# Samples' recurrent states loaded during the prompt's chunks, and the first diagonal products made at their end

## The chip, the cores and the metric

The kernel runs on one core of one Trainium2 chip. The metric is the device time of one launch in microseconds; the kernel before took 2115.5 us (median of 3 runs, 2113.93 to 2122.37 us). Engines are named as in the profile: PE (matrix products), DVE (vector), ACT (scalar), POOL (GpSimd), SP (issues the DMAs).

## The reference

The program is one inference step of a two-layer decoder trunk for a prompt of 512 tokens and 8 samples of one token each. Layer 0 mixes pooling and sparse attention; layer 1 is an RWKV-7 time mixer with 16 heads of 64. After each layer stands an MLP tail. The change lies in layer 1, in the recurrence:

```python
def wkv7_scan(s0, r, w, k, v, kk, a):
    def step(S, inp):
        r_t, w_t, k_t, v_t, kk_t, a_t = inp
        sa = jnp.einsum('nhij,nhj->nhi', S, -kk_t)
        S = S * w_t[:, :, None, :] + sa[..., None] * (kk_t * a_t)[:, :, None, :] + v_t[..., None] * k_t[:, :, None, :]
        return S, jnp.einsum('nhij,nhj->nhi', S, r_t)
```

For the prompt it runs over 512 steps from a zero state. For the 8 samples it is one step each from a given state, `state_wkv` (8 samples x 16 heads x 64 x 64 floats, 2 MB), and the new state is an output.

## The kernel before

Everything of layer 1 lies with channels on the 128 partitions: a tensor such as K, V, L, A or N_ is 128 x 8 x 520, where 8 is `KC` (channel groups of 128, two heads each) and 520 is `T`, the 512 prompt tokens and then the 8 samples. R is the tile `full`. `layer1` runs five blocks one after another: `mix_and_project`, `rates`, `chunks`, `sample_state`, `output`. A block gives each engine its own instruction list; between two blocks all five engines wait for one another, so no engine starts on the next block before the last one of them is through, and SP is through only when the stores it waits for have landed.

`chunks` runs the prompt's recurrence in 8 chunks of 64 tokens (`NCH`, `CH`). Per chunk DVE makes scaled sources from A and K (`tilde_sources`) and scaled targets from N_ and R (`tilde_targets`, which then counts `til_ready` up); PE forms score matrices, an inverse is built level by level by PE, ACT, DVE and POOL in turns, and at the end the state S (here the prompt's, 128 x 512) is updated by DVE (`new_state`, L2371 and L2373). POOL masks score matrices (L2291) and copies one half of a matrix (L2298). After the last chunk the state is turned on PE (L2227), copied by ACT and stored by SP (L2079, `out_wkv_p`), and SP waits for that store.

`sample_state` then does the samples' step. A vector that varies along a state's key index has to be the same on 64 partitions. It is spread in three steps, for each vector v of the five (N_, L, A, K, R) and each sample s of the eight:

1. POOL multiplies the doubled identity `ident2` with the vector's column, which gives a tile `dg[s]` with the vector on its diagonals (L2453, 128 x 512, 40 instructions).
2. PE multiplies `headones` with `dg[s]` into PSUM bank s (L2437, 40 products).
3. DVE uses bank s: for v = 0 a product with the state and a reduction (L2468, L2469), for v = 1 the decay (L2471), for v = 2 and 3 a product with a row factor and an addition to the state (L2474, L2476), for v = 4 a product and a reduction again (L2478, L2479).

The order is fixed by three counters. PE waits for `dg_ready` (the diagonal tile is there) and, from v = 1 on, for `spread_read` (DVE has read bank s of the vector before). POOL waits, from v = 1 on, for `spread` of the vector before (PE has read `dg[s]`). DVE waits for `spread` of its own vector. POOL and DVE also wait at first for `stage_in`, which SP's two loads raise: `ident2` again (L2422) and all states in one load of 2 MB into `Ss` (L2423, 128 x 4096, whole partitions contiguous). SP then loads three weight units (L217), waits for the end of v = 3 (`out_ready`), stores `Ss` in one transfer (L2426) and waits until it has landed. ACT makes the decay of the samples by one exponential at the block's start (L2442).

## Time and profile before

| | |
|---|---|
| median of 3 runs | 2115.5 us |
| span of the profiled execution | 2114.7 us |
| PE busy | 1926.9 us (91%) |
| DVE busy | 846.0 us (40%) |
| POOL busy | 706.4 us (33%) |
| ACT busy | 656.2 us (31%) |
| packets on the hardware DMA queue | 54218, 181.14 MB, 25.4% of 16 engines |

The profiled execution's own time is its span, 2114.7 us from the first to the last instruction, 0.8 us below the median. The page's busy shares are means over the whole span; the change touches a short part of it, from about 1226 us (the first chunk) to about 1549 us (the end of `sample_state`), so the stretch has to be read by itself. Times of rows are microseconds from the span's start. In rows of a timeline a bracket at the end says how long the engine was idle before and what ended that.

### The profile page before, as it was taken

The page shows a single profiled execution, that of the slowest core. Times are in us where ns is not written, and L with a number is a line of the kernel's source. Part 1 is how long each engine was busy: PE and PEld are TensorE (multiplying, and loading weights), DVE is VectorE, ACT ScalarE, POOL GpSimd, SP SyncE. Part 2 cuts the span into 40 slices and gives each one's busy share as a digit, 9 for nine tenths or more (in the row PEclk, how much of TensorE's full clock was granted, in tenths as well). Part 3 has the DMA queues.
Part 4 walks back from the last instruction along what each step waited for, and adds up shares of the span by engine and source line. Part 5 has one row for each costly group of instructions (what it writes and reads, how often), then busy time and mean ns, then how long its engine had stood idle before and what let it go on. Part 6 is the DMA issues. An engine that isn't in the chain of part 4 may idle for free. (4 is left out here: it accounts for less than half of the span.)

```text
span 2114.7 us, 50213 instructions
## 1 busy us (share of the span) xinstructions
PE 1926.9 (91%) x22747; PEld 1773.4 (84%) x22747; DVE 846.0 (40%) x1169; ACT 656.2 (31%) x1036; POOL 706.4 (33%) x314
## 2 busy tenths in 40 slices
PE   6998796999999999996999989997746999999998
PEld 5995574668999999996899779997235999999998
DVE  2004256864440042236331155652877542033242
ACT  3212244764431233222243232221012332133221
POOL 2320001653434344332143143331821434333332
PEclk9996898999999999998999679999877999999999
DMA  7201982253353222222220000001111232222310
GB/s 207 85 1 56 343 282 62 62 159 123 110 196 132 92 87 94 100 80 53 60 93 29 8 7 4 4 4 48 61 50 39 81 110 88 93 88 93 100 61 41
DMA packets 54432, 184.35 MB, mean 87 GB/s; under 512 B 17287, under 2 KB 28451, under 8 KB 40011
## 3 DMA queue, kind: packets, MB, share of 16 engines
q1 hardware_dynamic: 54218, 181.14, 25.4%
q8 instruction: 179, 2.93, 0.6%
q14 instruction: 35, 0.28, 0.0%
HBM read 173.26 MB, written 16.25 MB: 90 GB/s over the span
## 5 line engine op out<-in xcount | busy, mean ns | idle before, releaser
L324 POOL TENSOR_TENSOR ws_t<-ring,ws_t 128x2048 fp32r<-128x2048 f32 x80 | 368.1, 4601 | 596.5 <-ACT ws_t L297 596.5
L253 PE MATMUL P<-hidh,ws_t 128*128 128x260 f32 x2688 | 436.0, 284 | 10.3 <-DVE hidl L337 10.3
L253 PE MATMUL P<-uh,ws_t 128*128 128x260 f32 x2560 | 416.7, 284 | 6.5 <-DVE ul L393 6.5
L253 PEld LDWEIGHTS P<-hidh,ws_t 128*128 128x128 f32 x2688 | 371.7, 190 | 11.1 <-issue 11.1
L253 PEld LDWEIGHTS P<-uh,ws_t 128*128 128x128 f32 x2560 | 353.9, 189 | 7.8 <-DVE ul L393 7.3
L253 PE MATMUL P<-hidl,ws_t 128*128 128x260 f32 x1344 | 271.7, 284 | 0.0
L253 PE MATMUL P<-ul,ws_t 128*128 128x260 f32 x1280 | 258.2, 283 | 0.0
L297 ACT ACTIVATE ws_t<-ring 128x2048 fp32r<-128x2048 f32 x80 | 152.8, 1910 | 286.4 <-PE P L253 286.4
L253 PEld LDWEIGHTS P<-hidl,ws_t 128*128 128x128 f32 x1344 | 208.0, 189 | 0.0
L253 PEld LDWEIGHTS P<-ul,ws_t 128*128 128x128 f32 x1280 | 197.3, 189 | 0.0
L552 DVE TENSOR_TENSOR h<-h,P 128x520 f32<-128x520 f32 x48 | 33.4, 696 | 337.4 <-PE P L253 337.4
L1559 POOL TENSOR_SCALAR S_<-S_,st_ 128x512 f32<-128x512 f32 (+3 forms) x72 | 81.3, 1144 | 184.5 <-DVE st_ L1604 184.5
L575 DVE SCALAR_TENSOR_TENSOR act<-P,rstd 128x520 f32<-128x520 f32 x64 | 44.7, 698 | 213.6 <-PE P L253 212.2
L253 PE MATMUL P<-xmh,ws_mix 128*128 128x260 f32 x768 | 126.6, 285 | 2.0 <-ACT tg L1828 2.0
L253 PE MATMUL P<-xh_in,ws_in 128*128 128x260 f32 x640 | 105.0, 286 | 8.4 <-DVE xl_in L337 8.4
L2291 POOL TENSOR_TENSOR ring<-G,twa 128x512 f32<-128x512 f32 x48 | 68.4, 1425 | 132.3 <-DVE ring L2360 90.9
L253 PEld LDWEIGHTS P<-xmh,ws_mix 128*128 128x128 f32 x768 | 106.5, 188 | 3.1 <-issue 2.6
L524 ACT ACTIVATE sqr<-act 128x520 f32<-128x520 f32 x64 | 40.8, 638 | 217.8 <-DVE act L575 217.8
L324 POOL TENSOR_TENSOR ws_mix<-ring,ws_mix 128x2048 fp32r<-128x2048 f32 x12 | 55.9, 4662 | 147.0 <-ACT ws_mix L297 147.0
L337 DVE TENSOR_TENSOR hidl<-sqr,hidh 128x520 fp32r<-128x520 f32 x64 | 101.3, 1582 | 4.1 <-ACT hidh L333 4.1
L253 PEld LDWEIGHTS P<-xh_in,ws_in 128*128 128x128 f32 x640 | 89.3, 191 | 9.2 <-issue 8.4
L253 PE MATMUL P<-xml,ws_mix 128*128 128x260 f32 x384 | 77.2, 282 | 0.0
(353 smaller groups left out, 2994.4 us busy)
## 6 DMA issues: line engine op xcount, KB each, us to landing
ring<-in_weights SPq DMA_DIRECT2D x104, 1024.0 KB, 5.0
ring<-in_rows SPq DMA_DIRECT2D x32, 384.0 KB, 4.7
raw<-in_rows SPq DMA_DIRECT2D x32, 384.0 KB, 4.8
ring<-in_cv_slc SPq DMA_DIRECT2D x64, 128.0 KB, 2.3
full<-in_win_k SPq DMA_DIRECT2D x8, 512.0 KB, 4.0
ring<-in_win_v SPq DMA_DIRECT2D x8, 512.0 KB, 4.4
out_win_k<-in_win_k SPq DMA_DIRECT2D x8, 512.0 KB, 6.0
out_win_v<-in_win_v SPq DMA_DIRECT2D x8, 512.0 KB, 6.6
```

The costliest lines, as they stand in the source:

```text
L253: mm = pe.matmul(P[:, n // 2 % 2 * 4 + 2 * m + hf, 0:HT], w, xs[:, i * nk + k, hf * HT:(hf + 1) * HT], start=first_k and w is wh and xs is xh,
L297: act.activation(ws[:, u % 2, 0, :], ring[:, u % RING, :], ACT.Copy).then_inc(whead_ready, 1)
L324: pool.tensor_tensor(ws[:, u % 2, 1, :], ring[:, u % RING, :], ws[:, u % 2, 0, :].bitcast(F32), ALU.subtract).then_inc(wsplit_ready, 1)
L337: dve.tensor_tensor(dst, src, xh.bitcast(F32), ALU.subtract).then_inc(xsplit_ready, 1)
L524: act.activation(sqr[:, m % 2, :], act_[:, m % 2, :], ACT.Square).then_inc(hid_squared, 1)
L552: dve.tensor_tensor(hv, hv, tile(t + m), ALU.add).then_inc(tile_free, 1)
L575: dve.scalar_tensor_tensor(out=halves(act_[:, m % 2, :]), in0=tile(t + m), scalar=0.0, in1=halves(rstd[:, :]), op0=ALU.max, op1=ALU.mult)\
L1559: mm = pool.tensor_scalar(x, x, st[:, w % SB, 4 + j:5 + j], None, ALU.mult)
L2291: pool.tensor_tensor(XL[:, e % 2, :, :], G[:, c % 2, 0, :, 0, :], level[:, lv, :].unsqueeze(1).to_broadcast([128, KC, CH]), ALU.mult).then ...
```

## The change

The key columns of A are read for the last time per chunk by `tilde_sources`, so the 64 columns of chunk c are free once `til_ready` stands at c + 1. After the change, in order of the program:

- SP loads the state of sample c into A's columns of chunk c as soon as they are free: 8 loads of 256 KB in place of one of 2 MB (new L2085). In SBUF a partition's share of one load is 8 pieces of 64 floats, 520 floats apart; in DRAM it is 2 KB in one piece. `ident2` is kept from before instead of being loaded again.
- The decay's exponential is issued by ACT inside `chunks` (new L2277), after the exponentials of chunk 1.
- The 8 diagonal products of the first vector (N_) are made by POOL at the end of its list in `chunks` (new L2314), into the used-up columns of N_ itself, with no wait ahead of them.
- `sample_state` has no loads of its own but the weights. POOL starts there with the second vector (L) and waits for PE from the third on. PE reads the first vector's tiles from N_. DVE works on the states where they lie in A.
- The store of the samples' states is 8 transfers out of A (new L2437) in place of one.

On POOL, from its last copy of a masked matrix to the end of `sample_state`, before:

```order
L2298 COPY ring<-ring 128x8x32
L2073 UNCONDITIONAL_BRANCH
L2445 UNCONDITIONAL_BRANCH
L2453 TENSOR_TENSOR dg<-ident,N_ 128x512 x8
L2453 TENSOR_TENSOR dg<-ident,L 128x512 x8
L2453 TENSOR_TENSOR dg<-ident,A 128x512 x8
L2453 TENSOR_TENSOR dg<-ident,K 128x512 x8
L2453 TENSOR_TENSOR dg<-ident,full 128x512 x8
L2419 UNCONDITIONAL_BRANCH
```

and after (the branches stand where a block ends and the next begins):

```order
L2310 COPY ring<-ring 128x8x32
L2314 TENSOR_TENSOR N_<-ident,N_ 128x8x64 x8
L2078 UNCONDITIONAL_BRANCH
L2452 UNCONDITIONAL_BRANCH
L2459 TENSOR_TENSOR dg<-ident,L 128x512 x8
L2459 TENSOR_TENSOR dg<-ident,A 128x512 x8
L2459 TENSOR_TENSOR dg<-ident,K 128x512 x8
L2459 TENSOR_TENSOR dg<-ident,full 128x512 x8
L2431 UNCONDITIONAL_BRANCH
```

The 8 instructions on N_ have moved ahead of the boundary between the blocks; 32 instead of 40 are left behind it.

On SP, its whole lists of `chunks` and `sample_state`, before:

```order
L2077 DMA twa<-in_tri 128x128
L2077 DMA twa<-in_level 128x384
L2079 DMA out_wkv_p<-rstd 128x512
L2073 UNCONDITIONAL_BRANCH
L2420 UNCONDITIONAL_BRANCH
L2422 DMA ident<-in_ident 128x64
L2423 DMA Ss<-in_state_wkv 128x4096
L217 DMA ring<-in_weights 128x2048 x3
L2426 DMA out_wkv_s<-Ss 128x4096
```

and after:

```order
L2082 DMA twa<-in_tri 128x128
L2082 DMA twa<-in_level 128x384
L2085 DMA A<-in_state_wkv 128x8x64 x8
L2089 DMA out_wkv_p<-rstd 128x512
L2078 UNCONDITIONAL_BRANCH
L2432 UNCONDITIONAL_BRANCH
L217 DMA ring<-in_weights 128x2048 x3
L2437 DMA out_wkv_s<-A 128x8x64 x8
```

The load has moved up into `chunks`, ahead of the store of the prompt's state; both the load and the store now come in eight pieces.

```diff
--- before.py
+++ after.py
@@ -1688,8 +1688,13 @@
                     kk_root = sem("kk_root")
                     mix_and_project(R, K, V, L, N_, twa, tg, wa2, inv, kk_root)
                     A = sb(c1, "A", [128, KC, T])
+                    ident2 = sb(c1, "ident2", [128, 64])
+                    dec_ready = sem("dec_ready")
+                    dg_ready = sem("dg_ready")
+                    rows_landed = sem("rows_landed")
                     with ExitStack() as c2:
-                        start = {"ident2": sb(c2, "ident2", [128, 64]),
+                        start = {"ident2": ident2, "dec_ready": dec_ready, "dg_ready": dg_ready,
+                                 "rows_landed": rows_landed,
                                  "restart": sb(c2, "restart", [128, KC, CH + 1]),
                                  "E": sb(c2, "E", [128, 2, KC, CH + 1]),
                                  "Y": sb(c2, "Y", [128, 5, 2, 4, CH]),
@@ -1697,7 +1702,7 @@
                         start.update((n, sem("w_" + n)) for n in ("ls_ready", "ep_done", "em_done", "s_ready", "y_zero"))
                         rates(R, K, L, A, N_, twa, wa2, inv, kk_root, start)
                         chunks(R, K, V, L, A, N_, twa, start)
-                    sample_state(R, K, V, L, A, N_)
+                    sample_state(R, K, V, L, A, N_, ident2, dec_ready, dg_ready, rows_landed)
                     output(R, K, V, L, A, tg)
 
         def mix_and_project(R, K, V, xn, xx, twa, tg, wa2, inv, kk_root):
@@ -2075,6 +2080,11 @@
                     def _(sp):
                         for dst, src in ((tri, "tri"), (level, "level")):
                             sp.dma_start(dst, a[src]).then_inc(stage_in, 16)
+                        for c in range(NCH):
+                            sp.wait_ge(til_ready, c + 1)
+                            sp.dma_start(A[:, :, c * CH:(c + 1) * CH], a["state_wkv"][:, c, :, :])\
+                              .then_inc(start["rows_landed"], 16)
+                        sp.wait_ge(start["rows_landed"], 16 * NCH)
                         sp.wait_ge(x_ready, NCH + 1)
                         sp.dma_start(o["wkv_p"], X[:, :, :]).then_inc(stores, 16)
                         sp.wait_ge(stores, state["stores"])
@@ -2264,6 +2274,8 @@
                             act.activation(L[:, :, c * CH:(c + 1) * CH], by_n(4), ACT.Copy).then_inc(o_read, 1)
 
                         exps(1)
+                        act.activation(L[:, :, SEQ:T], L[:, :, SEQ:T], ACT.Exp, scale=-math.exp(-0.5))\
+                           .then_inc(start["dec_ready"], 1)
                         copies(0)
                         for c in range(NCH + 1):
                             for lv in range(LEV + 1):
@@ -2298,6 +2310,11 @@
                             pool.tensor_copy(Uf[:, :, 0:32].rearrange("p (h n) t -> p h n t", h=2),
                                              TU[:, :, 256:512].rearrange("p h (n t) -> p h n t", n=4)[:, :, :, 0:32])\
                                 .then_inc(uf_ready, 1)
+                        for c in range(NCH):
+                            pool.tensor_tensor(N_[:, :, c * CH:(c + 1) * CH],
+                                               ident2[:, :].unsqueeze(1).to_broadcast([128, KC, CH]),
+                                               N_[:, :, SEQ + c:SEQ + c + 1].to_broadcast([128, KC, CH]),
+                                               ALU.mult).then_inc(start["dg_ready"], 1)
 
                     @block.vector
                     def _(dve):
@@ -2397,33 +2414,27 @@
                             if c + 2 < NCH:
                                 decays(dve, step, c + 2, L, start)
 
-        def sample_state(R, K, V, L, A, N_):
+        def sample_state(R, K, V, L, A, N_, ident2, dec_ready, dg_ready, rows_landed):
 
 
 
             with ExitStack() as ctx:
-                ident2 = sb(ctx, "ident3", [128, 64])
-                S = sb(ctx, "Ss", [128, NS, KC, HD])
+                S = lambda s: A[:, :, s * HD:(s + 1) * HD]
                 dg = sb(ctx, "dg", [128, NS, KC, HD])
                 tmp = sb(ctx, "tmp", [128, NS, KC, HD])
                 sa = sb(ctx, "sa", [128, NS, KC])
-                dg_ready = sem("dg_ready")
                 spread = sem("spread")
                 spread_read = sem("spread_read")
                 out_ready = sem("out_ready")
-                dec_ready = sem("dec_ready")
-                state["stage"] += 32
-                landed = state["stage"]
-                state["stores"] += 16
+                state["stores"] += 16 * NS
                 VECS = 5
                 with nc.Block(no_gpsimd_drain=True) as block:
                     @block.sync
                     def _(sp):
-                        sp.dma_start(ident2[:, :], a["ident2"]).then_inc(stage_in, 16)
-                        sp.dma_start(S[:, :, :, :], a["state_wkv"]).then_inc(stage_in, 16)
                         stream_weights(sp, U_WO + RING)
                         sp.wait_ge(out_ready, 1)
-                        sp.dma_start(o["wkv_s"], S[:, :, :, :]).then_inc(stores, 16)
+                        for s in range(NS):
+                            sp.dma_start(o["wkv_s"][:, s, :, :], S(s)).then_inc(stores, 16)
                         sp.wait_ge(stores, state["stores"])
 
                     @block.tensor
@@ -2434,21 +2445,16 @@
                                 pe.wait_ge(dg_ready, n + 1)
                                 if v:
                                     pe.wait_ge(spread_read, n - NS + 1)
-                                pe.matmul(P[:, s, :], headones[:, :], dg[:, s, :, :].rearrange("p n j -> p (n j)"),
+                                x = dg[:, s, :, :] if v else N_[:, :, s * HD:(s + 1) * HD]
+                                pe.matmul(P[:, s, :].rearrange("p (n j) -> p n j", n=KC), headones[:, :], x,
                                           start=True, stop=True).then_inc(spread, 1)
-
-                    @block.scalar
-                    def _(act):
-                        act.activation(L[:, :, SEQ:T], L[:, :, SEQ:T], ACT.Exp, scale=-math.exp(-0.5))\
-                           .then_inc(dec_ready, 1)
 
                     @block.gpsimd
                     def _(pool):
-                        pool.wait_ge(stage_in, landed)
                         pool.wait_ge(dec_ready, 1)
-                        for v, x in enumerate((N_, L, A, K, R)):
+                        for v, x in ((1, L), (2, A), (3, K), (4, R)):
                             for s in range(NS):
-                                if v:
+                                if v > 1:
                                     pool.wait_ge(spread, NS * (v - 1) + s + 1)
                                 pool.tensor_tensor(dg[:, s, :, :],
                                                    ident2[:, :].unsqueeze(1).to_broadcast([128, KC, HD]),
@@ -2458,12 +2464,12 @@
                     @block.vector
                     def _(dve):
                         step = Chain(dve, dve_step, "dve")
-                        dve.wait_ge(stage_in, landed)
+                        dve.wait_ge(rows_landed, 16 * NS)
                         ps = lambda s: P[:, s, :].rearrange("p (n j) -> p n j", n=KC)
                         for v in range(VECS):
                             for s in range(NS):
                                 dve.wait_ge(spread, NS * v + s + 1)
-                                x, y = S[:, s, :, :], tmp[:, s, :, :]
+                                x, y = S(s), tmp[:, s, :, :]
                                 if v == 0:
                                     step(dve.tensor_tensor(y, x, ps(s), ALU.mult))
                                     mm = dve.tensor_reduce(sa[:, s, :], y, AX.X, ALU.add, negate=True)
```

## Rows read from the trace of the kernel before

**Rows 1.** Stretch, us; busy PE, PEld, DVE, ACT, POOL; clock, DMA share, GB/s.

```profile
1226.00:1470.00 244.00, 234.74 (x7200) 232.85 (x7200) 130.10 (x237) 58.47 (x142) 71.33 (x57) 0.96 0.02 5
1473.00:1549.00 76.00, 43.11 (x80) 14.71 (x80) 60.70 (x73) 0.26 (x1) 44.30 (x40) 0.81 0.25 97
```

**Rows 2.** Timeline of SP, both blocks' end: start, us, engine, line, operation.

```profile
1470.74 0.34 SPq L2079 DMA_DIRECT2D out_wkv_p<-rstd  x1
1473.24 0.33 SPq L2422 DMA_DIRECT2D ident<-in_ident  x1
1473.62 0.44 SPq L2423 DMA_DIRECT2D Ss<-in_state_wkv  x1
...
1536.90 0.34 SPq L2426 DMA_DIRECT2D out_wkv_s<-Ss  x1
1549.28 0.33 SPq L2511 DMA_DIRECT2D g<-in_rwkv_g  x1
```

**Rows 3.** Timeline of POOL, the same stretch.

```profile
1456.27 0.40 POOL L2298 COPY ring<-ring 128x256 f32<-128x256 f32 x1 [1.76 <-DVE ring L2360]
1481.86 8.16 POOL L2453 TENSOR_TENSOR dg<-ident,N_ 128x512 f32<-128x512 f32 x8 [25.19 <-DMA Ss<-in_state_wkv]
...
1506.23 8.16 POOL L2453 TENSOR_TENSOR dg<-ident,K 128x512 f32<-128x512 f32 x8
1517.21 11.79 POOL L2453 TENSOR_TENSOR dg<-ident,full 128x512 f32<-128x512 f32 x8 [2.83 <-PE P L2437]
```

**Rows 4.** Timeline of DVE, the same stretch.

```profile
1468.18 0.69 DVE L2373 TENSOR_TENSOR S<-S,Eend 128x512 f32<-128x512 f32 x1
1485.16 0.69 DVE L2468 TENSOR_TENSOR tmp<-Ss,P 128x512 f32<-128x512 f32 x1 [16.29 <-PE P L2437]
...
1502.73 0.69 DVE L2474 TENSOR_TENSOR tmp<-P,sa 128x512 f32<-128x512 f32 x1
1503.46 11.48 DVE L2476 TENSOR_TENSOR Ss<-Ss,tmp 128x512 f32<-128x512 f32 x1
...
1548.49 0.23 DVE L2484 COPY L<-sa 128x64 f32<-128x64 f32 x1
```

**Rows 5.** Timeline of PE's weight loads in `sample_state`.

```profile
1482.97 0.50 PEld L2437 LDWEIGHTS P<-dg,headones 128*128 128x128 f32 x2 [13.03 <-POOL dg L2453]
...
1487.99 0.19 PEld L2437 LDWEIGHTS P<-dg,headones 128*128 128x128 f32 x1 [0.26 <-issue]
...
1492.29 0.19 PEld L2437 LDWEIGHTS P<-dg,headones 128*128 128x128 f32 x1 [0.24 <-issue]
```

**Rows 6.** Clock by stretch, columns as in rows 1.

```profile
1472.00:1474.00 2.00, 0.00 (x0) 0.00 (x0) 0.00 (x0) 0.26 (x1) 0.00 (x0) 0.50 0.13 48
...
1488.00:1490.00 2.00, 2.00 (x6) 0.94 (x5) 1.90 (x4) 0.00 (x0) 2.00 (x3) 1.00 0.03 12
```

**Rows 7.** POOL's masks in `chunks`: ns min/median/max, first and last start.

```profile
L2291 POOL TENSOR_TENSOR ring<-G,twa x48: 1263/1275/1732, 1233.9 to 1453.2; 128x512 f32<-128x512 f32 x48
```

**Rows 8.** ACT's first copy in `chunks`.

```profile
1236.84 0.60 ACT L2246 ACTIVATE ring<-P 128x512 f32<-128x512 f32 x1 [4.43 <-PE P L2107]
```

**Rows 9.** DVE's last operation of `tilde_targets`, times as in rows 7.

```profile
L2321 DVE TENSOR_TENSOR AR<-full,E x8: 682/1760/1762, 1228.5 to 1420.8; 128x512 f32<-128x512 f32 x8
```

**Rows 10.** DMA packets from 976.5 to 978.0 us, while L1750 loads.

```profile
DMA packets 1413, 0.36 MB, mean 238 GB/s; under 512 B 1413, under 2 KB 1413, under 8 KB 1413
```

**Rows 11.** Issue of L1750, ns min/median/max, 128 x 8 x 64 floats.

```profile
L1750 SPq DMA_DIRECT2D V<-in_rwkv_w x1: 633/633/633, 974.8 to 974.8; - x1
```

**Rows 12.** Stores: issues, KB each, us from issue to landing.

```profile
out_wkv_s<-Ss SPq DMA_DIRECT2D x1, 2048.0 KB, 6.3
out_wkv_p<-rstd SPq DMA_DIRECT2D x1, 256.0 KB, 2.0
...
out_shift<-L SPq DMA_DIRECT2D x1, 36.0 KB, 7.9
```

**Rows 13.** DMA packets from 1003.5 to 1004.5 us, while L1752 stores `out_shift`.

```profile
DMA packets 1040, 0.04 MB, mean 37 GB/s; under 512 B 1040, under 2 KB 1040, under 8 KB 1040
```

## The prediction

> **What bounds the kernel now.** I read the sums by stretch first. While the prompt's chunks run, PE is busy for 234.7 of 244 us and the DMA engines for 2% of it. In the 76 us of the samples' step no engine is busy throughout (PE 43.1, DVE 60.7, POOL 44.3 us), so it is a chain of waits [rows 1]. The chain of waits on the page follows only the last 23% of the span and does not reach this place; I built the chain here from the timelines of SP, POOL, DVE and PE.
>
> SP shows where the blocks part. The store of the prompt's state is issued at 1470.74, the next block's first issue comes at 1473.24, the big load at 1473.62, and the block after starts at 1549.28 [rows 2]. I call 1473.24 the mark and count from it. POOL's bracket says that it waited for the load `Ss` before its first diagonal product at 1481.86, mark + 8.6 [rows 3]. DVE's first product comes at 1485.16, mark + 11.9, released by PE; its last instruction ends at 1548.72, mark + 75.5 [rows 4]. The next block starts 0.56 us after it, so the end of DVE is what the step waits for; the store of the states, issued at 1536.90, lands after 6.3 us at 1543.2 and is early by 5.5 us [rows 2, 4, 12].
>
> One row in between decides most of the working: the first L2476 takes 11.48 us, 1503.46 to 1514.94, against 0.69 us for its kind elsewhere (L2373) [rows 4]. It reads two tiles of SBUF. POOL meanwhile finishes the products of A and makes the 8 of K in one piece, 1506.23 to 1514.39, and DVE is through 0.55 us after POOL's last one [rows 3, 4]. DVE's product L2468, with one operand in PSUM, takes 0.69 us beside a busy POOL [rows 3, 4]. So I read: a DVE instruction with two SBUF operands does not get in while POOL issues back to back; it ends when POOL has to wait. POOL stops there because its next product (R, v = 4) needs PE's v = 3, which needs DVE. Up to that place the path is therefore POOL's, not DVE's: 32 products, 1481.86 to 1514.39, 1.016 us each.
>
> **The part ahead of the mark.** Added to the chunks: (a) POOL's 8 products of N_ follow its last copy, which ends at 1456.67. At 1.016 us each they end at 1464.8; at 1.27 us, the median of its masks, at 1466.9 [rows 3, 7]. The only DVE operation with two SBUF operands behind them is L2373 at 1468.18 [rows 4]. I take nothing; if each took the 1.73 us of the slowest mask they would end at 1470.5 and cost up to 2.3 us. (b) The exponential, 0.26 us on ACT by the stretch in which it stands now [rows 6], goes into a wait of 4.43 us before ACT's first copy [rows 8]: nothing. (c) Eight loads of 256 KB. What is queued behind them on SP is only the store of the prompt's state. The last one is released when the last `tilde_targets` ends, at about 1422.6, 48 us before that store [rows 2, 9], and a load of this shape moves at 238 GB/s, 1.1 us each [rows 10]. PE gets its instructions through the same engines, which are 2% busy; I take nothing, with a bound of 2 us for fetches behind 1.1 us of packets. The mark stays where it is.
>
> **From the mark to DVE's long instruction.** Gone are the wait for 2 MB, the second `ident2`, and 8 of POOL's 40 products. PE has all the tiles of v = 0 at the mark. Its first product let DVE start 2.19 us after its start (1482.97 to 1485.16) [rows 4, 5], so DVE starts at mark + 2.2 instead of mark + 11.9. From there to its first L2476 it needs the same 18.3 us (1485.16 to 1503.46): it arrives at mark + 20.5.
>
> POOL starts with L at the mark and is through at 8 x 1.016 = mark + 8.1. The first product of A then needs PE's ninth product. Before, PE loads 18 times for nine products (two passes each): the eighth load is at 1487.99, the eighteenth at 1492.29, ten steps of 0.43, and the ninth product ends about 0.86 later, 10.2 us after PE's start [rows 5]. The first loads lie further apart because the clock is granted at 0.50, 1.2 GHz, after PE's idle time; at 1488 it is back at 2.4 GHz [rows 6]. At the mark the clock is at 0.50 too (1472 to 1474) [rows 6], so I keep 10.2. POOL therefore waits 2.1 us, starts with A at mark + 10.3, and makes A and K in one piece, 16 x 1.016 = 16.3: mark + 26.6. Is it fed? PE is one product per 0.86 us, faster than 1.016, and DVE has read v = 1 by mark + 19.8, before K's later products need it: yes. DVE's L2476 ends 0.55 later, mark + 27.1. Before it ended at mark + 41.7 (1514.94). The gain is 14.6 us: 9.7 from the earlier start of DVE, 4.9 because its blocked instruction lasts 6.6 instead of 11.5 us.
>
> The Trainium skill, SBUF, "Who interferes with whom", has the same two parties (a DVE instruction with two SBUF inputs and a GpSimd one that reads SBUF) but says that the second waits until the first instruction finishes. By that the wait would be one product of POOL. The row of 11.48 us against 1.06 us for a product speaks against it; what it would make of the time stands below as a rival.
>
> **From there to the end.** 1514.94 to 1536.90 for the rest of v = 2 and v = 3, 11.82 more for v = 4, all paced by DVE: unchanged 33.8 us. So v = 3 ends at mark + 49.1, DVE at mark + 60.9, and the next block starts 14.6 us earlier, if the store is not later than DVE.
>
> **The store is what is late next.** It leaves in 8 transfers of 128 x 8 pieces of 256 B, 8192 pieces instead of 128 long rows, in the 11.8 us of v = 4. Before it had 5.5 us to spare. The trace has loads of this piece but no store of it. SP's issue of such a load takes 0.63 us [rows 11], 8 of them some 5.4 us, less than the data. The 2.10 MB at the load's 238 GB/s [rows 10] take 8.8 us; with the whole 2.0 us of a small store with long rows, `out_wkv_p`, around them [rows 12] it lands after 10.8 us: hidden by 1.0 us. Lower end: the old 6.3 us [rows 12]. Upper end: the only store of small pieces is `out_shift`, 36 B each, 1040 packets (1024 of data), 7.9 us to landing against 2.0 us for `out_wkv_p` [rows 12, 13]. Its packets are all taken up within one microsecond, so what costs is the writing at the far end, 5.9 us per 1024; eight times that and 2.0 is 49 us. I take 10.8, since 256 B is the loads' size and those 36 B pieces lie against one another in DRAM, while these do not share a line.
>
> The Trainium skill speaks against this edit: DMA: Bandwidth & Descriptors, "Specifications", wants 512 B or more per transfer for full rate and says that below it the engine reads, modifies and writes. No store of this piece in the trace shows it, and loads do not tell; what a double movement would cost is rival (1).
>
> **Sum.** 14.6 us less, with nothing added: 2114.7 - 14.6 = 2100.1 for the profiled span, which lies 0.8 below the median, so 2100.9.
>
> **Rivals.**
> (1) The store is moderately late. For it: every piece is small, and writes cost more than reads where `out_shift` shows it. Against it: the loads' rate. If each byte is moved twice, data take 17.6 us, landing 19.6; that is 7.8 beyond v = 4, the gain falls to 6.8: 2108.7. It costs anything only from 11.8 us on.
> (2) The other side: the store pays per piece what `out_shift` pays. 49 us from mark + 49.1 ends at mark + 98, 37 after DVE; net 22.6 us slower, 2138. It decides against the change from a landing time of 11.8 + 14.6 = 26.4 us on. Against it: adjacent 36 B pieces, as said.
> (3) DVE's long instruction does not shorten, because what blocks it is not POOL's run but something of its own length (11.5 us from its arrival at mark + 20.5: mark + 32.0). Gain 9.7: 2105.8. Against it: its end follows POOL's end by 0.55 us.
> (4) DVE gets in after one product of POOL: it would end at about mark + 22.2 (1.06 + 0.69 after its arrival), gain 19.5, 2096.0, with the store still hidden. That is the rule of the Trainium skill named above, SBUF. Or PE runs at full clock from the mark: nine products in 7.8 us, POOL never waits, K ends at mark + 24.4, gain 16.8: 2098.7.
> (5) It does not do what it says: the work moved into the chunks costs there what it gives (POOL's products against L2373, instruction fetches behind the loads, 2.3 and 2 us, or several times that). With 5 us: 2105.9.
>
> **Chances.** Forecast 0.50; (1) 0.24; (2) 0.09; (3) 0.05; (4) 0.07; (5) 0.05. About 0.5%, 10.6 us, is what a measurement of this kernel can tell from no change, so faster means below 2104.9. That takes the forecast, (4) and a good half of (1), where the store lands within 16 us: 0.50 + 0.07 + 0.14 = 0.71. Same: the rest of (1), (3) and (5), 0.20. Slower: 0.09. The range: from 2096, (4), to 2110, which takes in (1) and (3); outside lie (2), the far end of (1) and a little below, together 0.17.
>
> **What would show it.** In the changed profile: SP's first issue of the samples' block within 1 us of 1473.2; POOL's first product there at the same time; a wait of about 2 us before its products of A; DVE's first product with a state 2.2 us after it; one DVE addition of about 6.6 us, ending half a microsecond after POOL's products of K; then 33.8 us to DVE's last copy. The stores' median from issue to landing, and above all the gap between DVE's last copy and the next block: 0.6 us if I am right, more if (1) or (2) hold. I would be wrong if the mark moved later than 1475, if the long addition took 11 us again, or if the last store landed more than 12 us after the first issue.

## The result and the profile of the changed kernel

The changed kernel takes 2097.06 us (median of 4 runs, 2095.84 to 2100.76); the kernel before, run beside it on the same chip, 2116.15 us (2113.93 to 2122.37). The ratio is 0.9904, with a 95% interval from 0.9886 to 0.9923: some 19 to 20 us less, where 14.6 were forecast. The profiled execution spans 2096.1 us, 18.6 less than the one before.

SP's timeline (start, us, engine, line) shows that all of it lies in the samples' block:

```profile
1228.29 0.33 SPq L2082 DMA_DIRECT2D twa<-in_tri  x1
...
1472.60 0.36 SPq L2089 DMA_DIRECT2D out_wkv_p<-rstd  x1
1475.12 1.31 SPq L217 DMA_DIRECT2D ring<-in_weights  x3
1519.05 7.41 SPq L2437 DMA_DIRECT2D out_wkv_s<-A  x8
1531.44 0.35 SPq L2517 DMA_DIRECT2D g<-in_rwkv_g  x1
```

The mark is now 1475.12, 1.9 us later than before, but the chunks are not what made it so: from their first issue to the store of the prompt's state they take 244.31 us (1228.29 to 1472.60) against 244.26 before. The shift is there when they begin (1228.29 against 1226.48). From the mark to the next block it is 56.32 us against 76.04 [rows 2], 19.72 less. Behind the block another 0.8 us went (564.66 us to the span's end, before 565.42), ahead of the chunks 1.8 came: 19.7 + 0.8 - 1.9 is the span's 18.6. The sums by stretch, columns as in [rows 1]:

```profile
1228.00:1472.00 244.00, 235.06 (x7200) 232.95 (x7200) 130.13 (x237) 58.68 (x144) 79.41 (x64) 0.96 0.06 14
1475.00:1531.00 56.00, 39.94 (x80) 14.72 (x80) 50.70 (x73) 0.00 (x0) 38.44 (x32) 0.90 0.32 94
```

The chunks have gained 8 us of POOL's and the loads' traffic (5 to 14 GB/s) at no cost. In the second stretch DVE's busy time has fallen by 10.0 us, from 60.70 to 50.70, with the same 73 instructions. No DVE work was taken away; it is the blocked addition that has become short. POOL's timeline, with its idle time in brackets:

```profile
1458.42 8.17 POOL L2314 TENSOR_TENSOR N_<-ident,N_ 128x512 f32<-128x512 f32 x8
1475.14 8.16 POOL L2459 TENSOR_TENSOR dg<-ident,L 128x512 f32<-128x512 f32 x8 [8.55 <-POOLq L2078]
1485.24 8.17 POOL L2459 TENSOR_TENSOR dg<-ident,A 128x512 f32<-128x512 f32 x8 [1.93 <-PE P L2449]
1493.37 10.42 POOL L2459 TENSOR_TENSOR dg<-ident,K 128x512 f32<-128x512 f32 x8
1503.74 11.77 POOL L2459 TENSOR_TENSOR dg<-ident,full 128x512 f32<-128x512 f32 x8
```

and DVE's, where L2482 is the line that was L2476:

```profile
1477.32 0.69 DVE L2474 TENSOR_TENSOR tmp<-A,P 128x512 f32<-128x512 f32 x1 [6.66 <-PE P L2449]
...
1494.90 0.69 DVE L2480 TENSOR_TENSOR tmp<-P,sa 128x512 f32<-128x512 f32 x1
1495.63 1.37 DVE L2482 TENSOR_TENSOR A<-A,tmp 128x512 f32<-128x512 f32 x1
...
1530.65 0.23 DVE L2490 COPY L<-sa 128x64 f32<-128x64 f32 x1
```

DVE starts at mark + 2.2 (before + 11.9), which is 9.7 us. It reaches its first L2482 at mark + 20.5 and is through in 1.37 us, where the same addition took 11.48 [rows 4]: 10.1 us. Together 19.8, against the 19.72 of the block. POOL has stopped for 1.93 us before 1485.24, so DVE's addition falls into the 11th product since: (1495.63 - 1485.24) / 1.016 = 10.2. Before, POOL had started at 1481.86 and not stopped since, and the addition came at 1503.46, in the 22nd [rows 3, 4].

The store, 256 KB each (ns of issue min/median/max, then us to landing):

```profile
L2437 SPq DMA_DIRECT2D out_wkv_s<-A x8: 395/1093/1102, 1519.1 to 1525.4; - x8
...
DMA to landing us min/median/max: 2.6/4.3/4.4
```

The last one is issued at 1525.4 and lands 4.4 us later at the most, by 1529.8. That is 10.7 us after the first issue (forecast 10.8) and 1.1 us before DVE's end at 1530.88. The next block starts 0.56 us after DVE, as before.

### The profile page after: what moved, and what is told of

Its sections match the earlier page's. It is cut to its first block and busy times, and to the rows that moved or that the text cites. A ratio compares the mean times of both kernels' runs of the same rounds, so it can differ in the third digit from the quotient of the medians.

```text
span 2096.1 us, 50226 instructions
## 1 busy us (share of the span) xinstructions
PE 1924.9 (92%) x22747; PEld 1776.1 (85%) x22747; DVE 836.9 (40%) x1169; ACT 656.0 (31%) x1036; POOL 708.8 (34%) x314
## 5 line engine op out<-in xcount | busy, mean ns | idle before, releaser
L253 PE MATMUL P<-hidh,ws_t 128*128 128x260 f32 x2688 | 436.0, 284 | 10.3 <-DVE hidl L337 10.3
```

What stands on the lines that cost most here:

```text
L253: mm = pe.matmul(P[:, n // 2 % 2 * 4 + 2 * m + hf, 0:HT], w, xs[:, i * nk + k, hf * HT:(hf + 1) * HT], start=first_k and w is wh and xs is xh,
```

## The theories

The forecast's error is one instruction: why does an addition with two SBUF operands wait through POOL's products in one case and for a single one in the other? I call the products that POOL has made since it last stood still its run. Four theories; A, B and C were on record before experiments 1 to 4, D came up after them:

- **A, arrival:** it depends on where within one product of POOL the addition arrives, down to fractions of a microsecond.
- **B, reserve:** it depends on how many products are already released for POOL (their counters are up, so it need not wait for them) when DVE arrives.
- **C, place:** it depends on the tiles (the states in A instead of a tile of their own).
- **D, run:** it depends on how long POOL's run already is. In the 11th product DVE gets in, in the 22nd it doesn't.

Theory A is weak from the start: the addition arrives 0.27 us into a product before (1503.46 - 1481.86 - 21 x 1.016) and 0.23 us into one in the changed kernel (1495.63 - 1485.24 - 10 x 1.016), nearly the same place.

## The experiments

**1. A measuring stretch of short runs.** Behind the changed kernel come 48 episodes: POOL makes 8 diagonal products, DVE copies 60 to 1348 columns of PSUM and then adds two SBUF tiles. In half of them all eight products are released at once, in the other half ACT releases them one by one.

> The changed kernel with a measuring stretch added between the last MLP tail and the final store (its time says nothing, some 480 us are added; the outputs are the same). 48 episodes: POOL makes 8 diagonal products back to back (128x512, as in the samples' step), DVE makes a copy out of PSUM whose length grows from episode to episode (60 to 1348 columns, in 24 steps), and then one addition of two SBUF tiles of 128x512. In episodes 1 to 24 every product of POOL has long been released; in 25 to 48 each one waits for a counter that ACT raises every 0.9 us or so. Both tiles of DVE are contiguous. Theory A (arrival): how far into POOL's running product DVE's addition arrives decides, so that some copy lengths give a wait to the end of POOL's run (up to 7 us) and others a wait of at most one product (total under 1.8 us), alike in both halves. Theory B (reserve): the number of products that POOL has ready behind the running one decides: additions of 5 to 8 us throughout the first half, under 1.8 us throughout the second. Theory C (place of the tiles): contiguous tiles give long waits in both halves.

```profile
L2677 DVE TENSOR_TENSOR b_dd<-b_ro x48: 691/1172/1595, 2101.5 to 2547.2; 128x512 f32<-128x512 f32 x48
```

Of 48 additions none waits longer than a product (0.69 to 1.59 us), in both halves, and the time falls by 0.06 us for each step of 56 columns, back up to 1.59 when the next product has begun. The arrival decides a fraction of one product, no more. A, B and C had each forecast long waits in some of these episodes (B in the whole first half, C in both), and none came, so all three missed. But every addition arrives in the first or second product of a run of eight. Either the three are wrong or short runs never show the long wait, and this stretch can't tell which: its runs were too short, which I had not thought of.

**2. The loads alone.** The changed kernel with the 8 products of N_ back in `sample_state` (the new L2314 loop removed, `for v, x in enumerate((N_, L, A, K, R))`, `if v:`).

> The changed kernel with its 8 early products of N_ taken back into the samples' step, so that POOL makes all 40 there; the states still lie in A, loaded early. POOL then starts at the block's first issue and keeps the before's reserve over PE and DVE the before's phase, 8.6 us earlier. Theory A and theory B: the long addition is there again, about 11.5 us, and the samples' block takes 67.4 us from its first issue to the next block's (before 76.0, changed 56.3): 2107.5 us. Theory C (what matters is that the states lie in A with gaps between their rows): the addition takes 1.4 us, the block 57.5, 2097.5 us.

2107.14 us, ratio 0.9958 (0.9944 to 0.9971). The block takes 67.50 us, 8.5 less than before: the 8.6 us that POOL waited for the load [rows 3], and no more. POOL and, last, DVE:

```profile
1475.38 8.17 POOL L2454 TENSOR_TENSOR dg<-ident,N_ 128x512 f32<-128x512 f32 x8 [16.68 <-POOLq L2078]
1483.51 8.18 POOL L2454 TENSOR_TENSOR dg<-ident,L 128x512 f32<-128x512 f32 x8
1491.63 8.20 POOL L2454 TENSOR_TENSOR dg<-ident,A 128x512 f32<-128x512 f32 x8
1499.75 8.19 POOL L2454 TENSOR_TENSOR dg<-ident,K 128x512 f32<-128x512 f32 x8
```

```profile
1496.71 11.78 DVE L2477 TENSOR_TENSOR A<-A,tmp 128x512 f32<-128x512 f32 x1
```

The states lie in A here too, and the addition takes 11.78 us. C falls. It comes 21.33 us after POOL's start, at the turn from the 21st to the 22nd product, as POOL never stops.

**3. The products alone.** The changed kernel with the states loaded in one transfer into a tile of their own inside `sample_state`, and stored from it in one.

> The changed kernel with the states loaded as before, in one transfer of 2 MB into a tile of their own inside the samples' step, and stored in one; the 8 products of N_ stay at the end of the chunks. DVE starts when the load has landed, about 8.5 us after the block's first issue. POOL is then held back by PE, which is held back by DVE, and has no more than one product in reserve when DVE's first addition comes. Theory B: the addition takes about 1.4 us, the block about 62.5 us, 2102.5 us. Theory C: the addition waits for the end of POOL's products of K, 3 us or more, 2105 us. Theory A makes no forecast of the length here, either 1.4 or 3 and more.

2101.17 us, ratio 0.9916 (0.9897 to 0.9935), block 61.85 us.

```profile
1496.10 1.06 POOL L2455 TENSOR_TENSOR dg<-ident,A 128x512 f32<-128x512 f32 x1 [0.38 <-PE P L2445]
1497.55 1.06 POOL L2455 TENSOR_TENSOR dg<-ident,A 128x512 f32<-128x512 f32 x1 [0.38 <-PE P L2445]
1498.56 9.52 POOL L2455 TENSOR_TENSOR dg<-ident,K 128x512 f32<-128x512 f32 x8
```

```profile
1502.75 1.48 DVE L2478 TENSOR_TENSOR Ss<-Ss,tmp 128x512 f32<-128x512 f32 x1
```

With the old layout the addition is short. POOL, whose products of A PE releases one by one, stops for 0.38 us before each of them, the last time at 1497.55, and DVE arrives in the sixth product since (in the 13th since the longer stop before 1487.45, if stops as short as 0.38 us should not count). B had forecast this too, so run 3 does not part B from D. Of the change's two halves the early products are what shortens the addition, by 10 us. The early loads bring DVE's start to mark + 2.2; without them it waits for the one load until 1484.72, 8.0 us behind the block's first issue, which is still 4.0 us earlier than before. The halves are worth 8.5 and 14.2 us alone, 19.7 together.

**4. Another arrival.** The kernel before with a DVE copy of 200 columns of PSUM ahead of the first L2476.

```
+ if v == 2 and s == 0:
+     step(dve.tensor_copy(tmp[:, 7, ...][:, 0:200], P[:, 0, 0:200]))
```

> The kernel before with one copy of 128x200 out of PSUM on DVE (about 0.3 us) put directly ahead of the first of the 16 additions of two SBUF tiles, the one that took 11.48 us. Theory A: the addition arrives 0.55 instead of 0.27 us into one of POOL's products and takes at most 1.8 us, the block loses about 9.5 us: 2106.5 us. Theories B and C: POOL's run is not touched, the addition ends where it did, at 1514.9, and the time stays at 2116 us.

Ratio 0.9995 (0.9981 to 1.0009).

```profile
1504.85 0.37 DVE L2477 COPY tmp<-P 128x200 f32<-128x200 f32 x1
1505.25 11.09 DVE L2478 TENSOR_TENSOR Ss<-Ss,tmp 128x512 f32<-128x512 f32 x1
```

The addition arrives 0.4 us later in POOL's course, 0.68 us into a product, and ends with POOL's last product of K all the same. With the 0.27 and 0.23 us above, A falls.

**5. A measuring stretch of long runs.** As in 1, with 36 episodes of 26 products. DVE first makes 2, 5, 8, 12, 16 or 20 copies of 1.2 us from PSUM; ACT releases POOL's products all at once, or 1, 2, 3, 5 or 7 ahead of POOL.

> The changed kernel with another measuring stretch at its end (over 1 ms added; its time says nothing, the outputs are the same). 36 episodes: POOL makes 26 diagonal products in a row, each of which counts a semaphore up as in the samples' step; DVE makes d copies of 1.1 us out of PSUM and then one addition of two SBUF tiles, d = 2, 5, 8, 12, 16, 20. In the first six episodes every product is released from the start; in the others ACT releases them at POOL's own pace, 1, 2, 3, 5 or 7 products ahead of the one that is due. Theory B (reserve: released products behind the running one): the addition waits to the end of the run where 5, 7 or all are released, at every d, and for at most one product where 1 or 2 are. Theory D (run length: how many products POOL has made since it last stood still): short waits for d = 2 to 8, long for 16 and 20, whatever the reserve. If every wait is short, neither describes the samples' step and something else of it is needed.

Times of the addition in us, by the product of the run in which it arrives:

| released ahead | 3rd | 7th | 10th | 15th | 20th | 25th |
|---|---|---|---|---|---|---|
| all | 1.14 | 1.58 | 0.93 | 1.07 | 7.32 | 2.37 |
| 7 | 1.21 | 1.58 | 0.93 | 12.24 | 7.31 | 2.38 |
| 5 | 1.22 | 1.58 | 0.92 | 1.07 | 7.31 | 2.39 |
| 3 | 1.21 | 1.58 | 0.92 | 12.41 | 7.31 | 2.38 |
| 2 | 1.21 | 1.58 | 0.92 | 1.07 | 7.31 | 2.38 |
| 1 | 1.22 | 1.58 | 0.93 | 1.08 | 1.23 | 1.38 |

Rows of three of these additions (20th product, released one ahead; 20th, two ahead; 15th, three ahead) and of the run that the third falls into:

```profile
2388.61 1.23 DVE L2679 TENSOR_TENSOR b_dd<-b_ro 128x512 f32<-128x512 f32 x1
...
2552.24 7.31 DVE L2679 TENSOR_TENSOR b_dd<-b_ro 128x512 f32<-128x512 f32 x1
...
2683.84 12.41 DVE L2679 TENSOR_TENSOR b_dd<-b_ro 128x512 f32<-128x512 f32 x1
```

```profile
2669.24 26.45 POOL L2660 TENSOR_TENSOR b_pd<-ident,full 128x512 f32<-128x512 f32 x26 [0.53 <-ACT b_ad L2648]
```

That run ends at 2695.69 and the addition 0.56 us later, the distance of [rows 3, 4]. All 18 additions up to the 10th product are short. From the 20th on each waits for the run's end, except where every product is released just before POOL needs it. At the 15th both happen, two of six are long (the expectation of experiment 10 counts one of six, which is wrong). Reserve alone doesn't order the table: with all released ahead, and with 5, the 15th is short, with 3 and 7 it is long. Run length alone doesn't either. D had forecast long waits at the 20th and 25th whatever the reserve, and in the row of one ahead they take 1.23 and 1.38 us, although POOL's products follow one another there as closely as elsewhere (1.016 to 1.02 us from start to start, no idle time).

**6. Stop POOL in the kernel before.** The first product of K waits until DVE's first addition is through.

```
+ if v == 3 and s == 0:
+     pool.wait_ge(spread_read, 17)
```

> The kernel before with one more wait on POOL: its first product of K is made only when DVE's first addition of two SBUF tiles is done. If POOL's unbroken run is what holds DVE, the addition ends when the products of A do (1506.3 in the profile before, 2.9 to 3.5 us after its start instead of 11.5), the later additions take 0.7 us, and the samples' block takes 67.5 to 68 us instead of 76.0: 2108.5 us. If the length were of DVE's own making, the addition would still take 11 us and the block 76: 2117 us or, since K's products then start late, more.

2106.55 us, ratio 0.9962 (0.9950 to 0.9974), block 68.01 us: one wait is worth 8 of the block's 76 us.

```profile
1498.33 8.19 POOL L2455 TENSOR_TENSOR dg<-ident,A 128x512 f32<-128x512 f32 x8
1507.22 11.30 POOL L2455 TENSOR_TENSOR dg<-ident,K 128x512 f32<-128x512 f32 x8 [0.69 <-DVE Ss L2478]
```

```profile
1503.74 3.33 DVE L2478 TENSOR_TENSOR Ss<-Ss,tmp 128x512 f32<-128x512 f32 x1
...
1507.83 0.99 DVE L2478 TENSOR_TENSOR Ss<-Ss,tmp 128x512 f32<-128x512 f32 x1
```

The addition takes 3.33 us: it ends 0.55 us after A's products, which end at 1506.52, so it gets in when POOL stands. The second one, beside a POOL that runs again, takes 0.99.

**7 and 8. Break the run earlier.** The kernel before, with POOL's first product of A waiting for `spread_read` 11 (7) or 15 (8): a stop well ahead of the addition, with plenty in reserve.

> The kernel before with one more wait on POOL: its first product of A is made only when DVE has read three of the eight decays (1499.1 on the scale of the profile before, 1.0 us later than it was). POOL therefore stands still for a moment, and DVE's long addition arrives when it has made 4 products since. All of them, and those of K, are released long before they are due (about 6 us of reserve). Theory B: the addition is starved as before, to the end of K's products: 12.3 us, block 77 us. Theory D: the run is as short as in the changed kernel's or shorter, the addition takes 1 to 2 us, the block 67 us.

> The same with the wait for seven of the eight decays (1502.0): POOL stands still for 4 us, and DVE's addition arrives about 3 products into the new run. Theory B: starved to the end of K's products, 13 us and more, block 80 us. Theory D: 1 to 2 us, block 68 us.

```profile
1499.15 9.51 POOL L2455 TENSOR_TENSOR dg<-ident,A 128x512 f32<-128x512 f32 x8 [1.30 <-DVE Ss L2473]
```

```profile
1503.37 1.45 DVE L2478 TENSOR_TENSOR Ss<-Ss,tmp 128x512 f32<-128x512 f32 x1
```

```profile
1509.55 9.57 POOL L2455 TENSOR_TENSOR dg<-ident,A 128x512 f32<-128x512 f32 x8 [4.19 <-DVE Ss L2473]
```

```profile
1513.57 0.69 DVE L2478 TENSOR_TENSOR Ss<-Ss,tmp 128x512 f32<-128x512 f32 x1
...
1515.28 1.47 DVE L2478 TENSOR_TENSOR Ss<-Ss,tmp 128x512 f32<-128x512 f32 x1
```

One run each: 2106.39 and 2114.53 us, against 2114.91 us for the kernel before beside them. With one run neither time has an interval; the blocks, 66.04 and 69.03 us, say more (in 8 the block began at 1480.68, 7.4 us later than before, from something ahead of it that no run here explains, which hides its gain in the whole time). The first two rows are of 7, the last three of 8. In 7 the addition comes 4.2 us after the stop, in the fifth product, with the rest of A and K's first products released, about as many as in the kernel before, and takes 1.45 us. In 8 DVE itself had to wait 2.72 us for PE; its first addition comes in the fourth product and takes 0.69 us, the second in the sixth and takes 1.47. Run 7 is the clean one of the two: a stop of 1.3 us, 4.2 us ahead of the addition, undoes its wait. B, which had forecast 12.3 us there, falls as the deciding thing; D's forecast of 1 to 2 us came.

**9. Half the store.** The changed kernel storing only the states of samples 1 to 4; the other four are left out.

> The changed kernel with only four of its eight stores of the samples' states (samples 5 to 8 are left out of that output). If the eight stores, which land at gate + 54.7 by the profile of the changed kernel, 1.1 us ahead of DVE's end, are hidden, the samples' block keeps its 56.3 us. If they held the block's end, or if their reads slowed DVE, it would be shorter by up to 1 us and DVE's instructions beside them shorter than 0.69 us.

One run, 2100.42 us. The block takes 56.50 us against 56.32, and the next one starts 0.57 us after DVE's end (1533.22 to 1533.79). The store is hidden, all eight pieces of it.

**10 and 11. A longer head start.** Both let PE make four products and DVE use two of them at the end of `chunks`, ahead of the boundary between the blocks. 11 also has the line of 6.

```
+ for s in range(4):      # PE, end of chunks
+     pe.matmul(P[:, s, :]..., headones[:, :], N_[:, :, s * HD:(s + 1) * HD], ...)
+ for s in range(2):      # DVE, end of chunks
+     step(dve.tensor_tensor(y, A[:, :, s * HD:(s + 1) * HD], P[:, s, :]..., ALU.mult))
+     dve.tensor_reduce(start["sa"][:, s, :], y, AX.X, ALU.add, negate=True)
```

> The changed kernel with four of PE's eight products of the first vector and two of DVE's eight uses of it moved ahead of the block boundary, into the wait for the store of the prompt's state. DVE then has 2.9 us less to do behind the boundary and need not wait 2.2 us for PE; the boundary itself may move by 0.7 us. If DVE's first addition of two SBUF tiles is not held, the two blocks together are 4 to 5 us shorter: 2092.5 us. Theory D (run length): POOL no longer waits between its products of L and A, so DVE arrives about 15 products into a run, at the edge of where it was starved in the measuring stretch (one of six at 15, five of six at 20, counting runs without just-in-time release two of five and five of five): if it is starved, the addition lasts to the end of K's products, 8 to 9 us, and the gain turns into a loss of 3 us against the changed kernel, 2100 us. Theory B is out by then and would say the same.

> The same with POOL's first product of K waiting until DVE's first addition of two SBUF tiles is done, so that the run of products ends with those of A. Theory D: the addition takes at most 1.8 us, whatever the run's length, because POOL stands still then; both blocks together are 4 to 5 us shorter than in the changed kernel: 2092.5 us, the fastest of all.

As the boundary lies elsewhere here, the measure is the time from the issue of `out_wkv_p` to the next block: 58.84 us in the changed kernel, 63.22 in 10, 55.45 in 11. POOL and DVE of 10:

```profile
1477.28 8.18 POOL L2472 TENSOR_TENSOR dg<-ident,L 128x512 f32<-128x512 f32 x8 [9.90 <-POOLq L2081]
1485.42 8.18 POOL L2472 TENSOR_TENSOR dg<-ident,A 128x512 f32<-128x512 f32 x8
1493.56 8.16 POOL L2472 TENSOR_TENSOR dg<-ident,K 128x512 f32<-128x512 f32 x8
```

```profile
1492.52 9.74 DVE L2495 TENSOR_TENSOR A<-A,tmp 128x512 f32<-128x512 f32 x1
```

and of 11:

```profile
1495.37 11.31 POOL L2474 TENSOR_TENSOR dg<-ident,K 128x512 f32<-128x512 f32 x8 [0.70 <-DVE A L2497]
```

```profile
1493.62 1.60 DVE L2497 TENSOR_TENSOR A<-A,tmp 128x512 f32<-128x512 f32 x1
```

In 10 PE is so early that POOL no longer waits 1.93 us between L and A. Its run goes on, and the addition arrives 15.24 us after its start, at the turn from the 15th to the 16th product, and takes 9.74 us, to half a microsecond behind K's end. An edit that only starts work earlier makes the kernel slower than the changed one: 2102.89 us (0.9948, 0.9927 to 0.9968) against 2097.32 in the same set of runs. The intervals of the two ratios touch, but all four runs of 10 (2099.11 and up) lie above all four of the changed kernel (2098.93 and below), and the profile has the block's 4.4 us. D had forecast this loss. With the stop put back by hand, 11 takes 2096.78 us (0.9915, 0.9893 to 0.9936). Its block is 3.4 us shorter in the profile, but the time can't be told from the changed kernel's.

**12. The changed kernel again.**

> The changed kernel itself, in the same rounds as the two before it, for their comparison: 2097 us, with DVE's first addition at 1.4 us and the samples' block at 56.3 us. If the length of that addition is a matter of chance from one execution to the next and not of the program, it may be long here.

```profile
1486.08 8.18 POOL L2459 TENSOR_TENSOR dg<-ident,A 128x512 f32<-128x512 f32 x8 [2.03 <-PE P L2449]
```

```profile
1496.35 1.50 DVE L2482 TENSOR_TENSOR A<-A,tmp 128x512 f32<-128x512 f32 x1
```

2097.32 us, ratio 0.9922 (0.9904 to 0.9939), block 56.43 us: the wait before A, the 11th product and the short addition are all there again.

## Why the prediction was right or wrong

The forecast was 2100.9 us, the measured time is 2097.06. One step of it was wrong, the length of DVE's blocked addition. In the block the error is 5.1 us (19.7 gained, 14.6 forecast); over the span it looks smaller, 4.0 us, only because the parts outside the block came out 1.1 us longer, which has nothing to do with the forecast.

- **The bound.** Right: the samples' step is a chain that ends with DVE, and the time gained there is the time gained overall.
- **The part ahead of the mark.** Right at nothing. POOL's products of N_ end at 1466.59, 3.4 us before L2390 (the old L2373) at 1469.97, and are 1.06 us each, not a mask's 1.27. ACT's exponential stands at 1234.12 inside its wait for PE, which is still 4.27 us. The loads land in 2.9 to 3.1 us. The mark passed the 1475 that I had named as a sign of error, by 0.12 us, but for a shift that is older than the chunks; the better test was the chunks' own length, 244.31 against 244.26 us.
- **DVE's start and arrival.** Right: mark + 2.20 (forecast 2.2) and mark + 20.5 (20.5). The clock had the same course: granted 0.50, that is 1.2 GHz, from 1474 to 1478, and full, 2.4 GHz, from 1480 on.
- **POOL's course.** Right up to A: it waits 1.93 us (forecast 2.1) and starts with A at mark + 10.1 (10.3).
- **The long addition.** This step failed. I had read one row, 11.48 us ending half a microsecond after POOL's run, as a law for every run, and put the addition at 6.6 us; it took 1.37. K's products did not come in one piece of 8.1 us either but took 10.42, interleaved with DVE's additions, as the products of R did before (11.79 us) [rows 3]. The trace of before had spoken against my law, in rows that I did not read:

```profile
L2373 DVE TENSOR_TENSOR S<-S,Eend x8: 691/1265/1273, 1286.0 to 1468.2; 128x512 f32<-128x512 f32 x8
L2476 DVE TENSOR_TENSOR Ss<-Ss,tmp x16: 691/702/11482, 1503.5 to 1536.1; 128x512 f32<-128x512 f32 x16
```

  L2373 has two SBUF operands too. I had compared with its last case alone, 0.69 us; its median is 1.27 us. The case at 1453.80 stands beside a mask of POOL (1453.24 to 1454.51, after 3.50 us of idle time) and ends 0.56 us after it: a wait for one instruction. Of 16 additions L2476 one took 11.48 us and 15 took 0.69 to 0.71; eight of these, from 1518.60 to 1528.85, lie beside POOL's products of R, which it made without a stop from 1517.21 on. DVE ended at mark + 55.8, where I had 60.9: 5.1 us of error, all of it from this term (6.6 - 1.37 = 5.2).
- **Rival (4)** names what came: DVE gets in after one product, gain 19.5, 2096.0 us. Measured 19.7 in the block and 2097.06. Its rule, from the Trainium skill (SBUF — State Buffer, "Who interferes with whom": whoever issues first holds the shared way for one instruction), is borne out for short runs by the 48 additions of experiment 1. It is not borne out for long ones (11.48, 11.78, 11.09, 9.74 us). My forecast's reading was the reverse: right for the long run of before, wrong for this one. I gave the rule 0.07 because I asked which of the two held, and not under which condition each does.
- **From there to the end.** Right. I had 33.8 us from the addition's end to DVE's: measured 33.88 (1497.00 to 1530.88).
- **The store.** Right in size: 10.7 us, hidden by 1.1 us. The packets run from 1519.99 to 1529.30, at about 225 GB/s. That is far from rival (2)'s 49 us and from rival (1)'s 19.6, so neither came; together they had a third of the chances. The reason given, the loads' rate, is only partly right, and the close hit is partly luck: the 238 GB/s of [rows 10] are a mean that includes the start of a transfer, and from 977 to 978 us the same loads move at 284. Small pieces do cost here. Between 1538.5 and 1542.5 the old store, of long rows, moves at 397 GB/s, the new one between 1520 and 1529 at 229:

```profile
DMA packets 97, 1.59 MB, mean 397 GB/s; under 512 B 0, under 2 KB 0, under 8 KB 0
...
DMA packets 8159, 2.06 MB, mean 229 GB/s; under 512 B 8159, under 2 KB 8159, under 8 KB 8159
```

  So the store takes 10.7 us in place of 6.3; it costs nothing only because v = 4 hides it. The Trainium skill (DMA: Bandwidth & Descriptors, "Specifications") asks for 512 B or more for full rate and says that below it the engine reads, modifies and writes. The trace agrees on the rate, which is 58% of the long rows' for pieces of 256 B; the reading and modifying no run here shows. `out_shift`'s price, 5.9 us per 1024 pieces of 36 B, does not carry over to pieces of 256 B.

**What stays open.** That POOL's unbroken run makes the long wait is shown from both sides: breaking it makes the addition short (6 and 7), joining it makes the addition long (10). Where it turns is only bounded: short up to the 11th product in every case, both at the 15th, long at the 15th to 16th of experiment 10 and from the 20th on. Two things show that the count of products since POOL stood still is not yet the whole rule. In experiment 5 the additions at the 20th and 25th product were short when each product was released just before POOL needed it. And in the changed kernel POOL does not stand still from 1485.24 to 1515.51, yet DVE's additions after the first take 0.7 us each, to the end of that run: once DVE has got in, the count must begin anew or no longer matter. Products and microseconds of a run were not told apart either. What in POOL or in the way to SBUF changes in such a run, and what decides at the 15th, no run here shows.

## What to carry to other kernels

Where DVE needs two SBUF operands while POOL issues one product after another, look at how long POOL has gone without a stop, and without such a DVE instruction, when DVE arrives. A single wait of POOL on DVE in the middle of the run, for which POOL stood 0.69 us, gave back 8 us here. An idle time of an engine off the critical path may be what protects another one: before you fill it by an earlier start, ask what run it was breaking. And where one row is far out of its kind, look for rows of the same kind that don't show it before you make it a law: the condition lies in the difference.

## What the runs showed of the hardware

- An addition of two SBUF tiles (128 x 512) on DVE beside POOL's products waits for the product under way and no more (0.69 to 1.59 us in 48 of 48) while POOL's run is short, and for the run's end when it arrives some 15 to 22 products into it (9.7 to 11.8 us in the kernels), wherever the operands lie. In the measuring stretch it did not wait so when each product was released just in time (1.23 us at the 20th, 1.38 at the 25th).
- In between it goes either way: at the 15th product four additions took 1.07 or 1.08 us and two 12.2 and 12.4, in episodes that differ in how far ahead the products were released and, as far as the trace shows, in little else.
- Once an addition has got in, the following ones do too, at 0.7 us each, while POOL's products stretch from 1.02 to 1.47 us (11.77 us for the eight of R).
- A store of 2.1 MB in pieces of 256 B runs at about 229 GB/s, one of long rows at 397 (landing after 10.7 and 6.3 us). The first issue of a 256 KB part takes 0.40 us, about as long as a load of the same shape that stands alone (0.37), but those that follow up to 1.10 us: eight issues fill 7.4 us of SP's time, still less than the data.
